# Windowed attention: two score products in one TensorE insertion, four score banks, one bank for turned tiles and one for outputs

**Profiler page.** One profiled execution on the slowest core, in us unless ns is written; L12 is line 12 of the kernel. 1 busy time (PEld: TensorE's weight loads), 2 busy tenths in 40 slices (PEclk: granted clock), 3 DMA queues, 4 the chain that ended last, 5 costly groups with the idle time before them and its releaser, 6 DMA issues.

```text
span 1984.8 us, 26771 instructions
## 1 busy us (share of the span) xinstructions
PE 1939.3 (98%) x9868; PEld 1606.5 (81%) x9868; DVE 1494.9 (75%) x2606; ACT 891.6 (45%) x1723; POOL 323.8 (16%) x278
## 2 busy tenths in 40 slices
PE   8999999999999999999999999999999999999998
PEld 6777787888887788877788888888878878888786
DVE  7778877688888988878889998675366367777744
ACT  6456644655556534333531243462243244455532
POOL 0044332333332000000210001200020012222200
PEclk9999999999999999999999999999999999999999
DMA  4285951465665544444231156234032211101212
GB/s 167 63 237 172 264 134 43 170 197 179 202 188 175 177 167 155 142 170 138 70 133 39 36 136 166 97 111 170 33 121 75 75 51 38 41 27 44 111 54 95
DMA packets 79825, 241.30 MB, mean 122 GB/s; under 512 B 9296, under 2 KB 24144, under 8 KB 75728
## 3 DMA queue, kind: packets, MB, share of 16 engines
q1 hardware_dynamic: 73120, 192.12, 29.3%
q0 software_dynamic: 4272, 38.75, 8.1%
q10 hardware_dynamic: 2304, 8.73, 1.1%
HBM read 195.57 MB, written 68.16 MB: 133 GB/s over the span
## 4 chain that ended last, share of the span: by engine, by line
PE 87%; DVE 6%; ACT 3%; DMA 2%; issue 1%; POOL 1%; SPq 0%; DVEq 0%; ACTq 0%; POOLq 0%
PE banks L177 26%; PE banks L179 26%; PE banks L178 26%; PE banks L1039 3%; PE banks L1022 3%; DMA raw<-in_wstream 1%; PE banks L1055 1%; PE banks L1057 1%; ACT logits L1232 1%; DVE wL L172 1%; DVE mod_junk L2228 1%; DVE logits L1108 0%; PE banks L356 0%; DVE hm L2248 0%; DVE logits L1144 0%
## 5 line engine op out<-in xcount | busy, mean ns | idle before, releaser
L177 PE MATMUL banks<-u2H,wH 128*128 128x512 f32 (+1 forms) x704 | 259.9, 369 | 6.8 <-POOL u2L L439 3.1
L178 PE MATMUL banks<-u2L,wH 128*128 128x512 f32 (+1 forms) x704 | 255.7, 363 | 0.0
L179 PE MATMUL banks<-u2H,wL 128*128 128x512 f32 (+1 forms) x704 | 255.6, 363 | 0.0
L172 DVE TENSOR_TENSOR wL<-raw,wH 128x1024 fp32r<-128x1024 f32 x101 | 126.1, 1249 | 85.7 <-ACT wH L167 85.7
L1263 POOL TENSOR_SCALAR logits<-logits,stat 128x256 f32<-128x256 f32 (+3 forms) x96 | 121.4, 1306 | 303.2 <-DVE stat L1138 303.1
L2641 DVE SCALAR_TENSOR_TENSOR conv_out<-conv_in,par,conv_out 128x1295 f32<-128x1295 f32 x108 | 162.7, 1568 | 0.6
L177 PEld LDWEIGHTS banks<-u2H,wH 128*128 128x128 f32 x704 | 132.9, 189 | 30.2 <-issue 6.6
L179 PEld LDWEIGHTS banks<-u2H,wL 128*128 128x128 f32 x704 | 132.8, 189 | 21.1
L178 PEld LDWEIGHTS banks<-u2L,wH 128*128 128x128 f32 x704 | 133.0, 189 | 19.8 <-issue 0.2
L167 ACT CAST wH<-raw 128x1024 fp32r<-128x1024 f32 x101 | 105.9, 1048 | 84.0 <-DMA raw<-in_wstream 81.9
L177 PE MATMUL banks<-kpH,formH 128*128 128x512 f32 x336 | 131.8, 392 | 5.5 <-DVE hm L2248 3.4
(11 more groups left out here) (446 smaller groups left out, 5147.7 us busy)
## 6 DMA issues: line engine op xcount, KB each, us to landing
raw<-in_wstream SPq DMA_DIRECT2D x101, 512.0 KB, 3.6
mod_w<-in_mod_w SPq DMA_DIRECT2D x48, 512.0 KB, 4.1
hidden_scratch<-hid SPq DMA_DIRECT2D x64, 256.0 KB, 3.5
sraw<-in_sstream SPq DMA_DIRECT2D x28, 512.0 KB, 5.5
sums_scratch<-in_sblocks POOLq DMA_DIRECT2D x12, 1024.0 KB, 11.8
kpR<-hidden_scratch SPq DMA_DIRECT2D x24, 512.0 KB, 5.3
formR<-sums_scratch SPq DMA_DIRECT2D x28, 256.0 KB, 2.7
side_sum<-side_tap POOLq DMA_DIRECT2D x11, 647.5 KB, 5.3
```

What stands on the lines that cost most here:

```text
L172: eng.tensor_tensor(wL[:, u % R, :], raw[:, u % R, :], wH[:, u % R, :].bitcast(F32), ALU.subtract)\
L177: first = pe.matmul(out, aH, bH, start=start, stop=False, skip_group_check=more)
L178: pe.matmul(out, aH, bL, start=False, stop=False, skip_group_check=more)
L179: return first, pe.matmul(out, aL, bH, start=False, stop=stop, skip_group_check=more)
```

**Old kernel.**

| what | value |
|---|---|
| time, median of 3 (range) | 1989.87 us (1989.26 to 1994.0) |
| profiled execution, its time and span | 1986.57 us, 1984.8 us |
| TensorE busy, share of the span | 1939.3 us, 98% |
| VectorE, ScalarE, GpSimd busy | 75%, 45%, 16% |
| first and last score product of this attention | 1588.9 and 1855.8 us |
| in the window 1680 to 1720 us (40 us): TensorE, VectorE, ScalarE, GpSimd busy | 40.00, 32.16, 18.79, 12.32 us |
| score products of this attention | 384, of which 276 to 443 ns by kind and place |
| TensorE waits from 1586 to 1872 us that the trace names | one, 0.7 us |

**Computes.**

```python
def _odd_mix(...):
    cb, cc, cx, cg, q, k, v, ag = _split(h @ w_in, ...)      # projections
    s_win = einsum('bnqhgd,bnkhd->bnhgqk', qb, kw) * scale   # 128 queries x 384 keys
    s_ctx = einsum('bnqhgd,bchd->bnhgqc', qb, kc) * scale    # 128 queries x 256 context keys
    p_win, p_ctx = _sink_softmax([s_win, s_ctx], sink)
    att = p_win @ vw + p_ctx @ vc
    y_c = cb * _dwconv(cc * cx, c_conv_w) * silu(cg)         # the branch
    y_d = att * silu(ag)
    return concatenate([y_c, y_d]) @ w_out
```

**Patch.** Each step's first two score groups are both issued in the first slot and the context scores in the second; the third slot has none. The ring of score banks has four banks (0 to 3), turned tiles have one (4), outputs one (5). A slot's first tile is turned right after the value products, ahead of the scores; the second is turned after the slot's last filler. VectorE writes the first tile's low half ahead of the slot's logits and the second's after the slot's branch work; ScalarE's high halves are split in the same way. A step's value products wait for the previous step's output sum, where they waited for that of the step before it. The values' own transposes use banks 4, 5, 4 in place of 2, 3, 4.

```diff
+            T_RING, O_RING = (1, 1) if single else (2, 2)
...
+                    if k < N:
+                        slot.scores = [p for p in range(NP) if (scores_at or at)[p] == x]
...
+            def turned(i):
+                return (plan[i].turns[:1], plan[i].turns[1:]) if single else (plan[i].turns, [])
...
-                return banks[:, O_BANK + k % 2, 256 * kv:256 * kv + 256]
+                return banks[:, O_BANK + k % O_RING, 256 * kv:256 * kv + 256]
...
-                    if x == 0 and gate and k >= 2:
-                        pe.wait_ge(added, k - 1)
+                    if x == 0 and gate and k >= O_RING:
+                        pe.wait_ge(added, k - O_RING + 1)
...  (att_pe)
                     for tile in weighed(i):
                         weigh(*tile)
-                    if slot.pair is not None:
-                        scores(slot.k, slot.pair)
-                    for tile in slot.turns:
+                    if single:
+                        for tile in turned(i)[0]:
+                            turn(*tile)
+                    for p in slot.scores:
+                        scores(slot.k, p)
+                    if i == X:
+                        values(range(2, values_))
+                    if not single:
+                        for tile in turned(i)[0]:
+                            turn(*tile)
+                    fill.upto(slot.fill)
+                    for tile in turned(i)[1]:
                         turn(*tile)
-                    fill.upto(slot.fill)
...  (att_dve)
+                    if single:
+                        for tile in turned(i)[0]:
+                            low(*tile)
                     if slot.pair is not None:
                         logit(slot.k, slot.pair)
...
-                    for tile in slot.turns:
-                        low(*tile)
+                    if not single:
+                        for tile in turned(i)[0]:
+                            low(*tile)
                     if i == X:
                         values_low()
                     fill.upto(half(i))
+                    for tile in turned(i)[1]:
+                        low(*tile)
...  (att_act)
-                    for tile in slot.turns:
+                    for tile in turned(i)[0]:
                         tile_high(*tile)
                     if finished(i) is not None and gate:
                         out_high(finished(i))
                     fill.upto(half(i))
+                    for tile in turned(i)[1]:
+                        tile_high(*tile)
...  (the call)
-                        chain_max=True, waits=[(S["q_lo"], 10)], out_lows=win_o_lo, vz_free=(S["q_lo"], 10))
+                        chain_max=True, waits=[(S["q_lo"], 10)], out_lows=win_o_lo, vz_free=(S["q_lo"], 10),
+                        rings=(4, 4, 5, (4, 5, 4)), scores_at=(0, 0, 1), single=True)
```

More of the change, by code:

```diff
@@ L87, in __init__ @@
         self.k, self.x = k, x
-        self.pair, self.turns, self.exps, self.sums, self.fill = None, [], range(0), False, 0
+        self.pair, self.scores, self.turns, self.exps, self.sums, self.fill = None, [], [], range(0), False, 0
 class Filler:
@@ L881, in mixed_attention @@
                             pT, vsrc, vblocks, bulk, pace, gate=None, chain_max=False, zeroed=None, waits=(), out_lows=None,
-                            q_ready=None, factor=lambda st: 1.0, rings=(2, 2, 4, (2, 3, 4)), vz_free=None):
-            T_RING = 2
+                            q_ready=None, factor=lambda st: 1.0, rings=(2, 2, 4, (2, 3, 4)), vz_free=None, scores_at=None,
+                            single=False):
+            T_RING, O_RING = (1, 1) if single else (2, 2)
             S_RING, T_BANK, O_BANK, V_BANKS = rings
@@ L997, in att_pe, with values @@
                 fill = Filler(bulk_pe(pe))
-                def values():
-                    for b in range(vblocks):
+                def values(groups):
+                    for b in [b for b in range(vblocks) if b // 4 in groups]:
+                        if b % 4 == 0 and V_BANKS[b // 4] in V_BANKS[:b // 4]:
+                            pe.wait_ge(v_lo, before["v_lo"] + V_BANKS.index(V_BANKS[b // 4]) + 1)
                         m = pe.transpose(banks[:, V_BANKS[b // 4], (b % 4) * P:(b % 4 + 1) * P],
@@ L1067, in att_pe @@
                     if i == X:
-                        values()
+                        values(range(2))
                     fill.upto(half(i))
```

**Outcome.** Change in run time: +2.6%.

The change made the kernel slower: 2042.35 us (2038.86 to 2046.05) against 1989.57 us (1988.33 to 1994.0), a ratio of 1.0264 with a 95% interval of 1.0247 to 1.0281. That is some 53 us, and the range of the prediction ended at 2012.

What follows compares the result with a forecast made beforehand. The prediction took TensorE, busy for all 40 us of a window, to bound this attention. It summed 1989.9 - 3.5 (fewer score insertions) + 3.2 (second-tile insertions) + 8 (waits) to about 1998 us, range 1984 to 2012.

Steps and rivals of the forecast that it cites:

- The switches of TensorE cancel: On TensorE, savings from fewer score insertions and the cost of turning the second tile between fillers come out near zero.
- 3.5 us saved by 16 fewer score insertions: TensorE's score insertions fall from 48 to 32, each costing 0.22 us at its entry and before the transposes.
- 3.2 us for the second tile's own insertions: On TensorE, entering the second tile's transposes between fillers costs an estimated 0.10 us in each of 32 slots.
- The 0.12 us at the entry of a score group: On TensorE, an insertion's first pair of score products takes 0.29 us from start to start, the next 0.17.
- Only half a slot of filler is left for the second tile: Between TensorE's second-tile transposes and value products, filler falls from 4.3 us to some 2 us.
- TensorE waits 0.25 us in the mean of 32 slots, 8 us: New TensorE waits because VectorE reaches the second tile's subtraction late; an estimate, the largest term of the forecast.
- how late VectorE had been before: VectorE already ran late: both low halves ended at about 1708.4 us, beside value products that began at 1707.98.
- The 0.65 us for ScalarE's copy: For the second tile, ScalarE's copy and VectorE's subtraction take 0.65 us each, within some 2 us of filler.
- the way to a faster time: Rival: VectorE gets first tile and merged scores earlier, no wait, free transpose entry beside filler; about 1986 us; faster 0.16.

**Why the prediction was right in direction and wrong in size.**

The main cause of the measured 2.6% is the new order of the turned tiles, not the banks: with the new order alone, on the banks and score groups of the kernel before, the kernel took 2036.62 us, 2.5% more than the 1987.55 us of the kernel before in the same group of runs. Of these 49 us, 28 come with the second tile turned at the slot's end and the first ahead of the scores (2017.16 against 1988.62 us), and some 20 more with VectorE's first low half put ahead of the logits.

A turned tile is a block of probabilities that TensorE transposes into a bank; ScalarE writes its high half and VectorE its low half, and TensorE's value products need both. Filler is the other work that TensorE has between turning and use.

- *The switches of TensorE cancel.* The prediction put 3.5 us saved by 16 fewer score insertions against 3.2 us for the second tile's own insertions. The traces bear out a sum near zero, within some 2 us: 33.4 us of new idle time and 15.5 to 17.2 us of lower clock are 49 to 51 us, and the stage grew by 50.0. No run measured the two terms apart: four score banks with two for tiles, one for outputs and two for the filler would need nine banks, and the merged scores were not tried alone. In a first slot of the kernel after, the second tile's transposes begin 0.24 us after the product ahead of them, and the first product behind them takes 0.32 us from start to start where the next takes 0.23, so this insertion costs some 0.1 us, as estimated, but on leaving the transposes and not on entering them. The 0.12 us at the entry of a score group stands in the trace (0.29 us for the first pair, 0.17 for the next). The Trainium skill, "TensorEngine Tiling (Array Packing)", section "Key Properties", says that changing the tiling mode drains TensorE; the trace agrees as far as the first pair of a score group, on 64 rows, takes 0.12 us more, and that this is the drain is not shown.

- *Only half a slot of filler is left for the second tile.* This was right, and it was priced too low. With the second tile turned at the slot's end, two tile banks, two output banks and VectorE's first low half behind the logits as before, the kernel took 2017.16 us, 28 us over the kernel before, with 21.1 us of waits ahead of the value products; the prediction gave it 8 us.

- *TensorE waits 0.25 us in the mean of 32 slots, 8 us.* This step failed: the stage had 33.4 us of new idle time, with 29.2 us of waits ahead of the value products. The wait is not spread over the slots. Twelve waits of 1.0 to 3.3 us, one in each of twelve steps, add up to 26.6 us, and each is for the second tile of the step's first slot, the slot that also has the exponentials, the shift and the gating; the other two come at the end, where no filler is left. The estimate took as its measure how late VectorE had been before (low halves that ended at about 1708.4 us, beside value products that began at 1707.98), and left out that ScalarE's copy of the second tile stands behind the gated output, and so behind VectorE's logits and gating. A chain over three engines sets the wait: first tile turned, high half behind the exponentials, low half, logits, gating, high half of the second tile, low half, value product, 7.7 us from 1740.88 to 1748.60, 2.0 us of it with TensorE idle. The 0.65 us for ScalarE's copy was read from a row of VectorE alone; the copy took 0.59 us, which changes little.

- *The first low half ahead of the logits.* The prediction saw it as the way to a faster time (VectorE gets the first tile earlier and catches up). It is the opposite: VectorE works through its list in order and in one first slot stopped 3.3 us in front of that instruction, so that logits whose scores were written by 1742.20 us began at 1743.90. All such stops came to 100.3 us in the stage, against 1.9 us before; part of them only took the place of VectorE's waits for scores, which fell from 60.4 to 7.8 us. Moving that one instruction behind the logits and gating, with all else of the change kept, gave 2014.48 us, 28 us less.

- *The parts do not add.* The low half ahead of the logits, with the second tile turned early in the slot and two banks, costs 9 us (1997.58 against 1988.62); on top of the late second tile it costs 19 us (2036.62 against 2017.16). Read so, most of VectorE's stop was hidden while a whole slot of filler lay between turning and use.

- *The single bank for tiles.* With the merged scores and the single output bank it costs little where the second tile is turned late: 2014.48 us against 2017.16 us on the banks and scores of before, with VectorE's first low half behind the logits, and 2042.35 against 2036.62 us with it ahead. Where the second tile is turned early it is dear: 2050.64 us against 1997.58 us. So of the orders tried the single bank favours the late turn, and the late turn costs; the early turn on one bank with the first low half behind the logits was not tried. The single output bank shows in no wait of TensorE's products in this stage, and in 0.9 us of waits of its weight loads. It was not tried by itself.

- *The clock was left out of the sum, without a reason.* Before, the granted clock was 1.00 throughout the stage; after, up to 17 us went to six stretches at half clock (0.50), each of which began in or within 2 us behind such a wait.

Left open: whether ScalarE's order (exponentials and shift ahead of the first high half) is the better place to cut the chain, and what the first tile's turn ahead of the scores and the merged scores cost or save by themselves.

**What to carry to other kernels.**

Before an instruction is moved forward in an engine's list, look at what it waits for: on an engine that works in order, it holds up all that is behind it, and 28 us of this loss hung on one such place. When a product's operand goes through two other engines, add up the chain through their whole lists, with the waits that these lists meet, and compare it with the filler that lies between: turning the second tile with half of the filler left cost 28 us here, although VectorE was busy for only 32.16 of 40 us. And when a bank is given away, price the order that goes with it as well: with the second tile turned early, the kernel took 2050.64 us on the new banks and merged scores and 1997.58 us on the old.

**What the runs showed of the hardware.**

The granted clock fell in or after some of TensorE's waits and not after others of the same length. Windows of 5 us in the kernel after (length, TensorE busy, instructions, granted clock, DMA share, GB/s), behind waits that ended at 1748.60 (1.98 us), 1815.74 (3.31 us) and 1855.91 (3.11 us); the last row holds the end of its wait:

```profile
1750.00:1755.00 5.00, 5.00 (x26) 0.72 0.02 5
...
1815.00:1820.00 5.00, 4.26 (x32) 1.00 0.00 0
...
1855.00:1860.00 5.00, 4.09 (x21) 0.52 0.00 0
```

With the shorter wait of 1.98 us it fell, with the longer one of 3.31 us it stayed at full. In single microseconds behind the wait that ended at 1706.89 us (2.31 us) the lower level is plain, 0.50, which is 1.2 of 2.4 GHz, and it begins more than a microsecond after TensorE had gone back to work; a value between the two levels is the mean of a window that holds both:

```profile
1707.00:1708.00 1.00, 1.00 (x9) 1.00 0.00 0
1708.00:1709.00 1.00, 1.00 (x13) 0.72 0.06 16
1709.00:1710.00 1.00, 1.00 (x6) 0.50 0.00 0
...
1712.00:1713.00 1.00, 1.00 (x6) 1.00 1.00 405
```

With the waits that ended at 1790.75 (2.31 us) and at 1855.91 it fell while TensorE still stood: the mean was 0.86 from 1790.00 to 1790.50 us and 0.72 from 1855.00 to 1855.50, with no product in either.

The Trainium skill, "TensorE: Matmul & The Clock Gate", section "Part 1: The HAM clock gate", says that the gate has these two levels and goes by how busy TensorE has lately been; the trace agrees on the levels (0.50 and 1.00), and in that the clock fell in this stage only with waits of TensorE.
